# A hybrid encoder layer on eight cores: adaLN weights asked for in one go, normalisation moved one group ahead, and a second store ring

**Trace summary.** One profiled execution on the slowest core, in us unless ns is written; L12 is line 12 of the kernel. 1 busy time (PEld: TensorE's weight loads), 2 busy tenths in 40 slices (PEclk: granted clock), 3 DMA queues, 4 the chain that ended last, 5 costly groups with the idle time before them and its releaser, 6 DMA issues.

```text
span 1862.8 us, 26572 instructions; the slowest of 8 cores (1845.3 to 1862.8 us)
## 1 busy us (share of the span) xinstructions
PE 1689.9 (91%) x9747; PEld 739.0 (40%) x9747; DVE 958.7 (51%) x1294; ACT 1046.3 (56%) x1413; POOL 160.4 (9%) x180
## 2 busy tenths in 40 slices
PE   5998899787777599999999999998989999999998
PEld 1665555334333222232222222233664444444443
DVE  2233468648987524544554334237545553455544
ACT  1345677435644598868888888871334441254411
POOL 0100010111111000000000000000003330022200
PEclk8999999899988799989999999998999999999999
DMA  9955171221000381121110000007449993387712
GB/s 266 182 162 175 18 97 12 67 72 39 26 21 21 106 219 46 49 88 37 55 46 1 1 1 1 1 24 207 148 88 107 118 109 84 113 80 74 73 68 91
DMA packets 180509, 148.74 MB, mean 80 GB/s; under 512 B 112417, under 2 KB 160161, under 8 KB 179874
## 3 DMA queue, kind: packets, MB, share of 16 engines
q0 software_dynamic: 118608, 40.92, 20.0%
q1 hardware_dynamic: 59698, 104.03, 17.7%
q10 hardware_dynamic: 2080, 2.10, 0.4%
HBM read 160.14 MB, written 27.79 MB: 101 GB/s over the span
## 4 chain that ended last, share of the span: by engine, by line
PE 76%; DVE 10%; issue 5%; ACT 5%; DMA 2%; SPq 1%; POOL 0%; DVEq 0%; ACTq 0%; POOLq 0%
PE ps L1599 13%; PE ps L2029 8%; PE ps L2010 8%; PE ps L1573 8%; PE ps L2018 8%; PE ps L151 5%; PE ps L1605 4%; PE ps L440 4%; PE ps L1800 3%; PE ps L993 3%; DVE adas L1662 2%; PE ps L418 1%; PE ps L402 1%; DMA wab<-w_ada 1%; PE ps L1540 1%
## 5 line engine op out<-in xcount | busy, mean ns | idle before, releaser
L1643 ACT ACTIVATE PT<-ps 128x1024 bf16<-128x1024 f32 x512 | 501.3, 1020 | 96.7 <-PE ps L1573 78.1
L1599 PE MATMUL ps<-PT,vA 128*128 128x512 bf16 x1024 | 315.5, 388 | 6.7 <-DVE o L1688 6.6
L1573 PE MATMUL ps<-qT,kT 64*128 64x512 bf16 x1024 | 202.0, 392 | 5.8 <-DVE y L1399 4.4
L2010 PE MATMUL ps<-h2T,wgb 128*128 128x512 bf16 (+1 forms) x880 | 163.4, 337 | 1.3 <-DVEq L65 1.1
L2029 PE MATMUL ps<-wfob,actT 128*128 128x512 bf16 x704 | 156.3, 386 | 7.5 <-DVE actT L2080 7.5
L2018 PE MATMUL ps<-h2T,wub 128*128 128x512 bf16 x704 | 159.1, 379 | 1.4 <-DMA wub<-w_ffn_in 1.4
L1573 PEld LDWEIGHTS ps<-qT,kT 64*128 64x128 bf16 x1024 | 49.3, 93 | 186.3 <-issue 186.1
L2010 PEld LDWEIGHTS ps<-h2T,wgb 128*128 128x128 bf16 x880 | 76.2, 97 | 90.2 <-issue 2.8
L2050 ACT ACTIVATE facc<-facc 128x1024 f32<-128x1024 f32 x44 | 46.5, 1057 | 116.5 <-DVE facc L2069 116.5
L1599 PEld LDWEIGHTS ps<-PT,vA 128*128 128x128 bf16 x1024 | 59.7, 98 | 128.0 <-issue 128.0
L2029 PEld LDWEIGHTS ps<-wfob,actT 128*128 128x128 bf16 x704 | 69.7, 99 | 94.1 <-issue 13.8
(11 more groups left out here) (332 smaller groups left out, 2465.9 us busy)
## 6 DMA issues: line engine op xcount, KB each, us to landing
xt<-x SPq DMA_DIRECT2D x48, 512.0 KB, 6.0
wab<-w_ada SPq DMA_DIRECT2D x22, 1024.0 KB, 17.0
wgb<-w_ffn_in POOLq DMA_DIRECT2D x44, 256.0 KB, 4.8
wub<-w_ffn_in POOLq DMA_DIRECT2D x44, 256.0 KB, 5.6
x1s<-x1t SPq DMA_DIRECT2D x16, 512.0 KB, 6.2
xr<-x1s SPq DMA_DIRECT2D x16, 512.0 KB, 3.5
out<-ot SPq DMA_DIRECT2D x16, 512.0 KB
wfob<-w_ffn_out POOLq DMA_DIRECT2D x22, 256.0 KB, 6.5
```

The source lines that it names most:

```text
L1573: ins = pe.matmul(pb[2 * (n % 2) + sub][:, :], lhsT=kT[prt, h, kt * 128:(kt + 1) * 128], rhs=qT[prt, h, qg * 512:(qg + 1) * 512], start=Tr ...
L1599: pe.matmul(bank(sub, u)[:, :], lhsT=vA[:, kt, h * 128:(h + 1) * 128], rhs=PT[i % NPT][:, sub * 512:(sub + 1) * 512], start=kt == 0, stop= ...
L1643: act.activation(out=PT[i % NPT][:], in_=ps[:, b:b + 1024], func=AF.Exp, scale=0.125)._wait_ge(sc_ok.s, sc_ok.at(n)).then_inc(pt_ok.s, 1)
L2010: ins = pe.matmul(pb[k % 2][:, 0:r1 - r0], lhsT=wgb[wj][:, kc, :], rhs=h2T[:, kc, t0 - 1 + r0:t0 - 1 + r1], start=kc == 0, stop=kc == 7)
```

**Timings so far.**

- median of 3 runs: 1867.15 us (1867.09 to 1868.26)
- the profiled execution's own time: 1863.89 us
- its span on the slowest core: 1862.8 us
- TensorE matmul busy: 1689.9 us (91%)
- ScalarE busy: 1046.3 us (56%)
- VectorE busy: 958.7 us (51%)
- end of the front (first matmul behind its barrier): 333.94 us

**Task.**

```python
mod = c_act @ w_ada[l] + b_ada[l]
sh1, sc1, g1, sh2, sc2, g2 = [m[:, None, :] for m in jnp.split(mod, N_MOD, axis=-1)]
h = rmsnorm(x, norm1_w[l]) * (1.0 + sc1) + sh1
proj = h @ w_in[l]
q, k, v, z, xbc, dt_raw = jnp.split(proj, IN_SPLITS, axis=-1)
...
att = diff_attention(q, k, v, lam, lam_init, subln_w[l])
ssm = ssd_mixer(z, xbc, dt_raw, ...)   # xbc = silu(dwconv_centred(xbc)), one chunked scan per direction
mix = jnp.concatenate([att, ssm], axis=-1) @ w_out[l]
x = x + g1 * mix
```

**Patch.** All eight adaLN chunks get a buffer of their own (four lie where the normalised other half is written later), so none waits for an earlier one's matmuls. Own tokens' statistics (squares, scale factors) of groups 6 and 7, and the transposes of groups 5 to 7, are done one step earlier, with the squares placed between the evictions. Tiles 24 to 27 of x are asked for earlier. The last unit's copy, multiply-adds and SiLU are done in two halves of 1024 columns. In the SSD, values go out from four buffers of their own (in space that the forward pass uses later), keys and queries keep the three.

```diff
+    wab += [nc.alloc_sbuf_tensor_at(f"wabh{i}", [128, 8, 256], F32, offset=off_hTo + 8192 * i) for i in range(4)]
...
-        for i in range(4, 8):
-            sp.wait_ge(ada_mm.s, ada_mm.at(i - 4))
-            sp.dma_start(out=wab[i % 4][:], in_=wav[:, :, i * 256:(i + 1) * 256]).then_inc(w_in[i % 4].s, 16)
+        for i in (5, 7):
+            sp.dma_start(out=wab[i][:], in_=wav[:, :, i * 256:(i + 1) * 256]).then_inc(w_in[i].s, 16)
...
+                if gi == 3 and i == 0:
+                    for t in range(24, 28):
+                        load_x(t)
...
-        for t in range(24, 32):
+        for t in range(28, 32):
             load_x(t)
...
-            pool.wait_ge(ada_mm.s, ada_mm.at(6))
+            pool.wait_ge(ada_mm.s, ada_mm.at(7))
         pool.dma_start(out=wvv[:], in_=c.wv[:, :, 1024:1536]).then_inc(wv_in.s, 16)
...
         for s in range(NU + 2):
             if s == 6:
                 ln_wait_done(ln, pe, 7)
+            if s == 0:
+                ln_pe(c, ln, 5, xsrc)
             if s < NU:
                 pe_xb(s)
             if s == 0:
                 pe_dt_mm(0)
-                ln_pe(c, ln, 5, xsrc)
+                ln_pe(c, ln, 6, xsrc)
                 pe_dt_tr(0)
             if s == 1:
-                ln_pe(c, ln, 6, xsrc)
+                ln_pe(c, ln, 7, xsrc)
             if s >= 2:
                 pe_tok(s - 2)
-            if s == 2:
-                ln_pe(c, ln, 7, xsrc)
...
+        for i in (4, 6):
+            act.dma_start(out=wab[i][:], in_=wav[:, :, i * 256:(i + 1) * 256]).then_inc(w_in[i].s, 16)
...
         for s in range(NU + 1):
+            if s == 0:
+                for i in range(4):
+                    ln_act_square(c, ln, 24 + i, xsrc, xgate)
+                    ln_act_out(c, ln, 5, dst_of(5), (2 * i,))
+                ln_act_rstd(c, ln, 6)
-            if s < NU:
+            if s < NU - 1:
                 act_raw(s)
+            if s == NU - 1:
+                act_raw(s, (0, 1, 2))
+                act_mid(s, 0)
+                act_raw(s, (3, 4))
             if s == 0:
                 act.activation(out=dtT[:], in_=pb[7][:, :], func=AF.Copy)._wait_ge(dt_mm.s, dt_mm.at(0)).then_inc(dt_cp.s, 1)
-                ln_act_out(c, ln, 5, dst_of(5))
+                for i in range(4):
+                    ln_act_square(c, ln, 28 + i, xsrc, xgate)
+                    ln_act_out(c, ln, 6, dst_of(6), (2 * i,))
+                ln_act_rstd(c, ln, 7)
                 act_dt(0)
-                ln_act_stats(c, ln, 6, xsrc, xgate)
             if s == 1:
-                ln_act_out(c, ln, 6, dst_of(6))
-                ln_act_stats(c, ln, 7, xsrc, xgate)
-            if s == 2:
                 ln_act_out(c, ln, 7, dst_of(7))
-            if s < NU:
+            if s < NU - 1:
                 act_mid(s)
+            if s == NU - 1:
+                act_mid(s, 1)
-            if s > 0:
+            if 0 < s < NU:
                 act_silu(s - 1)
+            if s == NU:
+                act_silu(s - 1, 0)
+                act_silu(s - 1, 1)
...
+        ln_dve_out(c, ln, 5, dst_of(5))
+        ln_dve_mean(c, ln, 6)
+        ln_dve_diag(c, ln, 6)
         for i in range(2):
             dve.wait_ge(p_mm.s, p_mm.at(31))
...
+            if s == NU - 1:
+                dve_conv(s, 0)
+                dve_conv(s, 1)
...
+    vst = [nc.alloc_sbuf_tensor_at(f"svst{i}", [128, 512], BF16, offset=m.lo + 1024 * i) for i in range(4)]
     y1s = [m.sb(f"y1{i}", [128, 512], F32) for i in range(2)]; y2 = m.sb("y2", [128, 512], F32)
...
+        elif kind == "v":
+            k = sv_n[e]
+            if k >= 4:
+                act.wait_ge(vout[k % 4].s, vout[k % 4].at(k // 4 - 1))
+            act.activation(out=vst[k % 4][:], in_=b[:, :], func=AF.Copy)._wait_ge(p_mm.s, p_mm.at(use[e])).then_inc(p_ev.s, 1)
         else:
             k = st_n[e]
             if k >= 3:
```

More of the change, by code:

```diff
@@ L112, in ln_act_stats, with ln_act_square, ln_act_rstd @@
 def ln_act_stats(c, n, gi, src, gate):
-    act, stat = c.act, n.stat[gi % 2]
[L115 to L120, removed]
+    for i in range(4):
+        ln_act_square(c, n, 4 * gi + i, src, gate)
+    ln_act_rstd(c, n, gi)
+def ln_act_square(c, n, t, src, gate):
+    gate(c.act, t)
+    if t >= 2:
+        c.act.wait_ge(n.sq.s, n.sq.at(t - 2))
+    c.act.activation(out=n.junk[t % 2][:], in_=src(t)[:], func=AF.Square, accum_out=n.stat[t // 4 % 2][:, t % 4:t % 4 + 1]).then_inc(n.sq.s, 1)
+def ln_act_rstd(c, n, gi):
+    act, stat = c.act, n.stat[gi % 2]
     act.activation(out=stat[:, 4:8], in_=stat[:, 4:8], func=AF.Ln)._wait_ge(n.ms.s, n.ms.at(gi)).then_inc(n.ln.s, 1)
@@ L153, in ln_pe, with ln_act_out @@
         ins.then_inc(n.tr.s, 1)
-def ln_act_out(c, n, gi, dst):
-    for kc in (0, 2, 4, 6):
+def ln_act_out(c, n, gi, dst, which=(0, 2, 4, 6)):
+    for kc in which:
         c.act.activation(out=dst(kc), in_=c.pb[n.banks[kc % 4]][:, :], func=AF.Identity, scale=n.s_col[:, kc:kc + 1],
@@ L207, in front @@
     c.mC = m.lo
+    off_hTo = m.lo
     hTo = m.sb("hTo", [128, 8, NQ], BF16)
@@ L242, in front @@
     c.mC = m.lo; m.lo = end
+    assert 4 * 8192 <= 8 * NQ * 2
+    wab += [nc.alloc_sbuf_tensor_at(f"wabh{i}", [128, 8, 256], F32, offset=off_hTo + 8192 * i) for i in range(4)]
     mrow = nc.alloc_sbuf_tensor_at("mrow", [1, 2048], F32, offset=off_hTw)
@@ L250, in front @@
     cm_in = Sig(nc, "cm_in", 16); pc_in = Sig(nc, "pc_in", 16); pr_in = Sig(nc, "pr_in", 16); pos_in = Sig(nc, "pos_in", 16)
-    w_in = [Sig(nc, f"wada_in{i}", 16) for i in range(4)]
+    w_in = [Sig(nc, f"wada_in{i}", 16) for i in range(8)]
     x_in = [Sig(nc, f"x_in{i}", 16) for i in range(8)]
@@ L524, in pe_prog @@
         for i in range(8):
-            pe.wait_ge(w_in[i % 4].s, w_in[i % 4].at(i // 4))
+            pe.wait_ge(w_in[i].s, w_in[i].at(0))
             for kc in range(8):
-                ins = pe.matmul(pb[4 + i // 2][0:1, (i % 2) * 256:(i % 2 + 1) * 256], lhsT=cact[:, kc:kc + 1], rhs=wab[i % 4][:, kc, :], start=kc == 0, stop=kc == 7)
+                ins = pe.matmul(pb[4 + i // 2][0:1, (i % 2) * 256:(i % 2 + 1) * 256], lhsT=cact[:, kc:kc + 1], rhs=wab[i][:, kc, :], start=kc == 0, stop=kc == 7)
             ins.then_inc(ada_mm.s, 1)
@@ L575, in act_k, with act_raw @@
         act.activation(out=kraw[:], in_=pb[5][:, :], func=AF.Copy)._wait_ge(p_mm.s, p_mm.at(8 * gi + 3)).then_inc(p_ev.s, 1)
-    def act_raw(u):
+    def act_raw(u, which=range(5)):
         for si, (c0, c1, r0) in enumerate(segs(u)):
+            if si not in which:
+                continue
             if si == 0:
@@ L593, in act_halo, with act_mid @@
         act.activation(out=rawh[:, 0:3], in_=pb[2][:, 0:3], func=AF.Copy)._wait_ge(xb_mm.s, xb_mm.at(NS * (ch + 7) + (0 if ch == 6 else 1))).then_inc(h_raw.s, 1)
-    def act_mid(u):
+    def act_mid(u, part=None):
         half, ch = units[u]
@@ L601, in act_mid, with act_silu @@
             act.wait_ge(xb_silu.s, xb_silu.at(u - 2))
-        act.activation(out=acc[u % 2][:], in_=raws[u % 2][:, 1:2049], func=AF.Identity, bias=pc[:, CB + ch:CB + ch + 1],
-                       scale=pc[:, CW + 3 * ch + 1:CW + 3 * ch + 2])._wait_ge(xb_raw.s, xb_raw.at(NS * u + NS - 1)).then_inc(xb_mid.s, 1)
-    def act_silu(u):
+        a, b = (0, 2048) if part is None else (1024 * part, 1024 * part + 1024)
+        act.activation(out=acc[u % 2][:, a:b], in_=raws[u % 2][:, 1 + a:1 + b], func=AF.Identity, bias=pc[:, CB + ch:CB + ch + 1],
+                       scale=pc[:, CW + 3 * ch + 1:CW + 3 * ch + 2])._wait_ge(xb_raw.s, xb_raw.at(NS * u + (2 if part == 0 else NS - 1))).then_inc(xb_mid.s, 1)
+    def act_silu(u, part=None):
         half, ch = units[u]
+        a, b = (0, 2048) if part is None else (1024 * part, 1024 * part + 1024)
         if half == 0 or ch < 4:
@@ L614, in act_silu @@
             out = BT[:, ch - 4, :] if ch < 6 else CT[:, ch - 6, :]
-        act.activation(out=out, in_=acc[u % 2][:], func=AF.Silu)._wait_ge(xb_acc.s, xb_acc.at(u)).then_inc(xb_silu.s, 1)
+        act.activation(out=out[:, a:b], in_=acc[u % 2][:, a:b], func=AF.Silu)._wait_ge(xb_acc.s, xb_acc.at(u + (part or 0))).then_inc(xb_silu.s, 1)
     def act_dt(half):
@@ L696, in dve_dt, with dve_conv @@
                               op=ALU.mult).then_inc(aa_ok.s, 1)
-    def dve_conv(u):
+    def dve_conv(u, part=None):
         half, ch = units[u]
-        raw = raws[u % 2]; a = acc[u % 2]
+        p0, p1 = (0, 2048) if part is None else (1024 * part, 1024 * part + 1024)
+        raw = raws[u % 2][:, p0:p1 + 2]; a = acc[u % 2][:, p0:p1]
         if u < 2:
             dve.wait_ge(rz.s, rz.at(1))
-        dve.scalar_tensor_tensor(out=a[:], in0=raw[:, 0:2048], scalar=pc[:, CW + 3 * ch:CW + 3 * ch + 1], in1=a[:], op0=ALU.mult,
-                                 op1=ALU.add)._wait_ge(xb_mid.s, xb_mid.at(u)).then_inc(st.s, 1); c.nd += 1
-        dve.scalar_tensor_tensor(out=a[:], in0=raw[:, 2:2050], scalar=pc[:, CW + 3 * ch + 2:CW + 3 * ch + 3], in1=a[:], op0=ALU.mult,
```

(40 more changed lines are left out.)

**Forecast.** TensorE was taken to run nearly without a break, its few breaks being winnable: 5 us (adaLN), 6.5 (unit gaps), 2 (barrier) and 4 (values' ring), together 17.5 us, from 1867 to about 1849.5 us, range 1839 to 1861.

**Effect.** The edit hardly moved the run time (-0.3%).

The changed kernel took 1863.59 us (median of 20 runs), the kernel before 1868.24 us in the runs beside it: a ratio of 0.997 with a 95% interval of 0.9961 to 0.998, so 5.6 us faster (3.7 to 7.3 us, as shares of 1867 us) where 17.5 us were forecast. Ratios here leave out runs in which some cores were held to a lower clock, while the medians include them; for the experiments, whose runs scattered more, the ratio is the number to read.

A forecast was written before the change was run, and what follows sets the result against it.

The forecast's parts named there:

- I count 5 us: Gain forecast in TensorE's wait for the fifth adaLN chunk: 5 us of 9.4 us, as DMA engines are full to 60 us.
- the adaLN gap: TensorE's 9.4 us break for the fifth adaLN chunk, forecast to shrink but not vanish whole.
- The moved normalisation: Second and third convolution unit: squares and scale factors move ahead of ScalarE's evictions, winning 6.5 us of TensorE's waits.
- the halved last unit: Barrier ending the front: halving the last unit overlaps about a quarter of the 8.6 us wait, winning 2 us.
- 13.4 less 7: Unit waits of 6.3 and 7.1 us, less 5 us of remaining waits and 2 us for a new group 5 wait.
- The values' own ring: SSD's backward pass: separate store buffers for values take 4 us of the 7.8 us that TensorE waits.
- the 7.8 us of waits put down to the ring: TensorE's breaks for the store ring in the SSD's backward pass, of which 4 us were to be won.
- The strongest way to the other side: Key weights and x delay last chunk and first group, squares still hold TensorE; about 1870 us; chance of slower 0.05.

**Why the prediction was wrong.**

The direction was right, the size was not: 17.5 us forecast, 5.6 us (3.7 to 7.3) measured. The main cause is the adaLN part. It was to win 5 us and cost 12: the first key projection started at 81.9 us as a mean over the cores, against 69.9 us before. With this part alone undone the first key projection was at 69.4 us, all later stages up to the SSD's forward pass began 11.0 us earlier than in the changed kernel, and the kernel ran 0.75% (0.32 to 1.18%) faster than the one before, about 14 us, where the other parts had been forecast to give 12.5.

- **The step that failed was "I count 5 us" for the adaLN gap.** It divided 8 MB of chunks, 2 MB of x and 1.4 MB of tables by 260 GB/s and compared the 44 us with the moment when the last chunk had been needed, about 50 us. That sum takes for granted that the chunks come ahead of other traffic and in the order in which TensorE multiplies them. They did neither. Chunks 4 and 6 went to ScalarE's queue and passed what stood on SyncE's; chunks 5 and 7 stayed on SyncE's, behind constants, the first group's x and the positions. Chunk 4 came 8 us earlier than before, and TensorE then waited 21.09 us for chunk 5, until 53.94 us.
- **The key weights made most of it, read at the first key projection.** Their request hangs on chunk 4's matmuls, and with chunk 4 early it went out at 33.5 us instead of 44.5, onto DMA engines already full. In the profile of the changed kernel (start and end, length, busy engines, granted clock, DMA share, GB/s) the share was at its limit from then on, and TensorE stood still:

```profile
33.50:54.00 20.50, 0.06 (x1) 0.09 (x2) 9.23 (x26) 7.31 (x15) 1.00 (x1) 0.57 1.00 226
28.00:33.50 5.50, 4.05 (x19) 1.29 (x16) 0.00 (x0) 0.00 (x0) 0.02 (x1) 1.00 0.98 304
```

  When the key weights alone were asked for one chunk later, chunk 5 landed at 44.96 us and the first key projection started at 74.1 us: 7.8 of the 12 us. The kernel's time did not resolve this (ratio 0.9972, 0.9943 to 1.0002, against the changed kernel's 0.997). The prediction named this competition and then left about 1 us for it: 44 against 50 us, of which 5 were counted as won.
- **The rest fits the order of the queues, but no run shows it by itself.** Two chunks of 1 MB passing on ScalarE's queue are about 7 us at 304 GB/s, an estimate from the row above, and put chunk 5 at 44 to 45 us where the fifth chunk had come at 37.4; with the key weights out of the way it came at 44.96. The Trainium skill, page "DMA: Bandwidth & Descriptors", section "Queues, rings and completion order", says that each DMA engine serves the queues with work in turn, a packet at a time. The trace of that run is in line with it: chunk 4, behind 2 MB on ScalarE's queue, was multiplied from 28.4 us on, and chunk 5, behind x and the positions on SyncE's, came 16.6 us later.
- **Another order alone wins nothing either.** With chunks 5 and 7 first on SyncE's queue the adaLN matmuls ended at 41.6 us as a mean, the positions came late in their place (VectorE waited for them until 50.5 us), the first key projection was at 84.7 us and the kernel took 0.44% (0 to 0.87%) longer than the one before. That order with the positions ahead of the two chunks, or with the key weights later, was not run.
- **The moved normalisation and the halved last unit were right in mechanism and mis-sized, as far as the traces show; no run undid either alone.** 6.5 us (13.4 less 7 is 6.4) and 2 us were forecast, 11.8 us came as a mean (251.2 us from the first key projection to the barrier, against 263.0). The adaLN part is not the source: without it the stretch lasted 252.7 us. On the core whose rows are shown the stretch shrank by 11.2 us (263.5 to 252.3): the unit waits by 6.5 us as forecast (13.41 to 5.16, with the new one of 1.76), the barrier's wait by 1.1 of the 2. Another 3.8 us were not in the sum: the matmuls behind the two long waits had run at a lower clock, which the section on the hardware shows.
- **The values' own ring was right in mechanism and too small.** 4 us forecast, 6.3 us measured in the backward pass; with the shared ring put back that pass lasted 86.0 us again, against 80.1. Of the 7.8 us of waits put down to the ring 1.6 were not its own: they stayed.
- **The strongest way to the other side** was half right: key weights and x sent beside the chunks through full DMA engines did delay the last chunks, but ScalarE's squares between the evictions did not hold TensorE as long as before (6.27 and 7.14 us became 2.85 and 2.31), and its time, 1870 us, was too high because it left these gains and the value ring's out. Without the adaLN part the same changes reach the forward pass 17.2 us earlier than before (402.2 against 419.4).

**What to carry to other kernels.**

Where the DMA engines are full, asking for one transfer earlier chooses anew which one is late, so list all that is on its way with the moment at which each piece is needed: here it was chunk 5 in the one order and the positions in the other. Look for requests that hang on the progress of what is made faster: here the key weights' request was tied to chunk 4 and moved forward by 11 us by itself. When a sequence that is consumed in order is spread over two queues, look at what stands ahead of each piece on its own queue: chunk 5, behind the first group's x, came some 16 us later than chunk 4 on the other queue even with the key weights out of the way, while with chunks 5 and 7 in front, still over two queues, all eight were multiplied without a break.

**What the runs showed of the hardware.**

A wait can cost more than its length. Windows of TensorE in the kernel before (start and end, length, busy engines, granted clock, DMA share, GB/s), the wait for the second unit and what followed it:

```profile
176.80:183.00 6.20, 0.00 (x0) 0.00 (x0) 1.58 (x6) 5.93 (x11) 0.00 (x0) 0.75 0.70 246
183.00:188.50 5.50, 5.45 (x25) 2.21 (x25) 4.17 (x2) 1.01 (x3) 0.00 (x0) 0.67 0.00 0
```

and the same places in the changed kernel, on the same core:

```profile
196.00:198.80 2.80, 0.02 (x1) 0.00 (x0) 1.44 (x4) 2.80 (x4) 0.00 (x0) 1.00 0.00 0
198.80:202.50 3.70, 3.63 (x23) 1.77 (x24) 3.66 (x2) 1.01 (x2) 0.00 (x0) 1.00 0.02 4
```

On core 4 the same wait, a little later, ended otherwise (its timeline row, then the windows of the wait and of what followed):

```profile
201.19 5.48 PE L453 MATMUL ps<-hTo,wxb 128*128 128x512 bf16 x24 [2.85 <-ACT raw L599]
```

```profile
198.30:201.20 2.90, 0.05 (x2) 0.04 (x2) 1.52 (x4) 2.90 (x4) 0.00 (x0) 1.00 0.00 0
201.20:204.90 3.70, 3.70 (x12) 1.43 (x13) 3.66 (x2) 0.93 (x2) 0.00 (x0) 0.64 0.00 0
```

After 6.2 us without a matmul the granted clock of the next 5.5 us was 0.67 on average, between its two levels of 1.2 and 2.4 GHz, and 24 matmuls took 5.57 us (5.44 to 6.23 us behind the two long waits on all eight cores). After the wait of some 2.85 us in the changed kernel they took 3.79 us on six of the eight cores, at a granted clock of 1.00 on the core shown first, but 5.48 us on cores 4 and 5, at 0.64 on core 4. So the length of the wait does not settle by itself whether the clock falls. On the core whose rows are shown, shortening the two waits (5.57 and 5.81 us became 3.79 each) won 3.8 us beyond the waits themselves; as a mean over the cores it was 3.7 us. The Trainium skill, page "TensorE: Matmul & The Clock Gate", section "Part 1: The HAM clock gate", has the clock depend on how busy the array has lately been, with half and full rate as its two states. These windows agree: the lower clock follows stretches without matmuls.

The DMA engines' rate at a nearly full share was not one number. In the changed kernel it was 304 GB/s from 28.0 to 33.5 us, with adaLN chunks, x and positions on their way, and 226 GB/s from 33.5 to 54.0 us, in which the key weights, converted to bf16 on their way from GpSimd's queue, were among the transfers. The key weights alone are not the reason. In the kernel before they were asked for at 44.53 us and landed 18.6 us later, and with them on their way the rate was 302 GB/s:

```profile
44.50:54.00 9.50, 9.50 (x46) 3.63 (x43) 2.74 (x7) 0.84 (x5) 3.65 (x5) 1.00 1.07 302
```

What makes the rate fall was not tried.
